# Order of the weight transfers in an expert loop: gate n+1 issued behind up n and down n instead of ahead of them

## The edit

The loop of `rest_of_pass` issues up n, down n and gate n+1 in this order, where it issued gate n+1, up n, down n. The waits, slots and transfers stay the same ones, and the last pairs, which stood outside the loop, are folded into it. There the order was already up 14, down 14, gate 15, up 15, down 15.

```diff
             def rest_of_pass(first):
 
-                with sp.Fori(0, PAIRS // 2 - 2) as j:
+                with sp.Fori(0, PAIRS // 2 - 1) as j:
                     for o in (1, 2):
                         n = 2 * j + o
+                        up_down_of(n, first + n)
                         gate_of(n + 1, (o + 1) % 2, first + n)
-                        up_down_of(n, first + n)
-                n = PAIRS - 3
-                gate_of(n + 1, 0, first + n)
-                up_down_of(n, first + n)
-                up_down_of(n + 1, first + n + 1)
-                gate_of(n + 2, 1, first + n + 1)
-                up_down_of(n + 2, first + n + 2)
+                up_down_of(PAIRS - 1, first + PAIRS - 1)
```

## What the kernel has to compute

```python
D_MODEL = 1024; SEQ = 256; MOE_EXPERTS = 32; MOE_HIDDEN = 512
...
def hierarchical_moe(hn, w_rg, b_rg, w_re, b_re, w_e_gate, w_e_up, w_e_down):
    ...
    comb = jnp.sum(jax.nn.one_hot(gid, MOE_EXPERTS, ...) * wts[..., None], axis=1)
    out = jnp.zeros_like(t)
    for e in range(MOE_EXPERTS):
        hid = jax.nn.silu(t @ w_e_gate[e]) * (t @ w_e_up[e])
        out = out + comb[:, e:e + 1] * (hid @ w_e_down[e])
    return out.reshape(b, l, d)
```

## Where the time went without the edit

| what | value |
|---|---|
| median of 3 runs | 1057.51 us (1057.22 to 1057.65) |
| profiled execution: own time, span | 1058.74 us, 1057.0 us |
| TensorE busy, share of the span | 955.9 us, 90% |
| mean granted TensorE clock | 0.960 |
| share of the chain that ended last: TensorE, DMA | 61%, 12% |
| DMA rate, page's slices of 26.4 us from 608 to 1004 us | 421 to 422 GB/s in nearly all |
| TensorE's waits for `up_b` weights, 650 to 1057 us | 18.5 us in 9 waits |

### Its profile

The page is one execution under the profiler, slowest core; times in us unless marked ns, Lnnn a source line. Parts: engine busy times, 40 slices in busy tenths (PEclk is TensorE's granted clock), DMA queues, the critical chain, the costliest instruction groups (busy, mean ns, idle before and its releaser), DMA issues.

```text
span 1057.0 us, 14518 instructions
## 1 busy us (share of the span) xinstructions
PE 955.9 (90%) x5791; PEld 678.1 (64%) x5791; DVE 474.3 (45%) x863; ACT 303.5 (29%) x505; POOL 160.3 (15%) x133
## 2 busy tenths in 40 slices
PE   3988698999999999989888999998989899898995
PEld 2978698889898999968766443444435344443443
DVE  5589997766576775356447121211112111211213
ACT  4443334665656544334433000000000000000002
POOL 3113534883555000000000000000000000000000
PEclk8998899999999999999997999999999989998998
DMA  9453333334333585549355799999999999999990
GB/s 218 128 160 120 120 121 120 121 120 120 102 99 116 166 235 172 173 147 349 120 199 206 318 421 421 421 421 422 422 422 422 422 422 422 422 422 422 421 400 40
DMA packets 110333, 277.72 MB, mean 263 GB/s; under 512 B 14859, under 2 KB 78387, under 8 KB 85707
## 3 DMA queue, kind: packets, MB, share of 16 engines
q1 hardware_dynamic: 110138, 276.50, 69.3%
q10 hardware_dynamic: 144, 0.52, 0.1%
HBM read 275.96 MB, written 1.05 MB: 262 GB/s over the span
## 4 chain that ended last, share of the span: by engine, by line
PE 61%; DVE 13%; DMA 12%; issue 6%; POOL 4%; ACT 3%; SPq 1%; DVEq 0%; POOLq 0%
PE bank L1796 17%; DMA up_b<-in_w_e_up_dram 11%; PE bank L1442 8%; PE bank L1444 8%; PE bank L1443 8%; PE bank L1826 8%; PE bank L1784 3%; DVE work L1058 3%; POOL work L573 3%; PE bank L1813 2%; ACT hi_w L599 2%; DVE work L1060 2%; DVE lo_w L909 1%; DVE work L1061 1%; POOL ysT L561 1%
## 5 line engine op out<-in xcount | busy, mean ns | idle before, releaser
L1442 PE MATMUL bank<-u_hi,hi_w 128*128 128x256 f32 x624 | 187.3, 300 | 21.3 <-ACT work L656 11.2
L1444 PE MATMUL bank<-u_hi,lo_w 128*128 128x256 f32 x624 | 180.7, 290 | 0.0
L1443 PE MATMUL bank<-u_lo,hi_w 128*128 128x256 f32 x560 | 162.7, 291 | 0.0
L909 DVE TENSOR_TENSOR lo_w<-raw_w,hi_w 128x2048 fp32r<-128x2048 f32 (+1 forms) x57 | 129.9, 2282 | 52.3 <-ACT hi_w L599 52.1
L1442 PEld LDWEIGHTS bank<-u_hi,hi_w 128*128 128x128 f32 x624 | 124.1, 199 | 25.7 <-issue 24.9
L1796 PE MATMUL bank<-up_a,xg 128*64 128x512 f32 x256 | 123.0, 634 | 18.5 <-DMA up_b<-in_w_e_up_dram 18.5
L599 ACT ACTIVATE hi_w<-raw_w 128x2048 fp32r<-128x2048 f32 x68 | 128.3, 1889 | 31.8 <-PE bank L1444 29.1
L1444 PEld LDWEIGHTS bank<-u_hi,lo_w 128*128 128x128 f32 x624 | 124.0, 199 | 0.0
L1826 PE MATMUL bank<-down_a,moe_buf 128*64 128x512 f32 x256 | 115.1, 601 | 9.5 <-DVE xg L1378 7.6
L1796 PE MATMUL bank<-up_b,xg 128*64 128x512 f32 x256 | 123.2, 635 | 0.0
L1826 PE MATMUL bank<-down_b,moe_buf 128*64 128x512 f32 x256 | 115.5, 603 | 0.0
(11 more groups left out here) (319 smaller groups left out, 1836.8 us busy)
## 6 DMA issues: line engine op xcount, KB each, us to landing
raw_w<-in_w_in_dram SPq DMA_DIRECT2D x34, 1024.0 KB, 5.5
up_b<-in_w_e_up_dram SPq DMA_DIRECT2D x32, 1024.0 KB, 22.9
up_a<-in_w_e_up_dram SPq DMA_DIRECT2D x32, 1024.0 KB, 20.9
down_a<-in_w_e_down_dram SPq DMA_DIRECT2D x32, 1024.0 KB, 17.3
down_b<-in_w_e_down_dram SPq DMA_DIRECT2D x32, 1024.0 KB, 19.4
gate_a<-in_w_e_gate_dram SPq DMA_DIRECT2D x16, 1024.0 KB, 18.9
gate_b<-in_w_e_gate_dram SPq DMA_DIRECT2D x16, 1024.0 KB, 20.9
gate_c<-in_w_e_gate_dram SPq DMA_DIRECT2D x16, 1024.0 KB, 20.3
```

What stands on the lines that cost most here:

```text
L909: tt(lo_w[:, m % RING, 0:w], raw_w[:, m % RING, 0:w], hi_w[:, m % HI_RING, 0:w].bitcast(F32), ALU.subtract).then_inc(lo_done, 1)
L1442: mm(dst, left[0], right[0], start=first, stop=False)
L1443: mm(dst, left[0], right[1], start=False, stop=False)
L1444: return mm(dst, left[1], right[0], start=False, stop=last)
```

## A guess before measuring

Bound taken: weight traffic at 421 to 422 GB/s, only the tail TensorE's. Stream end 8.5 us later, less 5.1 us slack, gives 3.4 us; plus 0.9 us for the clock: 1061.8 us, range 1059.0 to 1065.0 us.

## Timing with the edit

The kernel needs nearly the same time, 0.5% more.

The changed kernel takes 1062.52 us (1060.28 to 1065.11), the kernel before, run beside it, 1057.37 us (1055.98 to 1057.65): a ratio of 1.005, 95% interval 1.0035 to 1.0064. It is slower, by about 5.1 us of the medians. The profiled executions are 3.8 us apart in span (1060.8 and 1057.0 us); that of the kernel before, at 1058.74 us, lies 1.4 us above its median.

A forecast was written before the change was run, and what follows sets the result against it.

The forecast's parts named there:

- The restart of the queue: Start of the loop: first request at 597.14 us instead of 589.46 us, so the weight stream ends about 8.5 us later.
- The bound by traffic, 421 to 422 GB/s: Expert stage from about 591 us: the queue moves weights at 421 to 422 GB/s without a gap until about 1029.4 us.
- The arrival of up 15: Tail: with the late stream, weights of up 15 hold TensorE until about 1029.7 us, putting 3.4 us on the end.
- Earlier waits that the order of use shortens give nothing back: TensorE's weight waits before the tail: shortening them gains 0 us, since the traffic sets the pace.
- slack: Second half of up 15 in the kernel before: used 5.1 us after TensorE could see it, subtracted from the 8.5 us.
- The lower clock: Tail: the now frequent waits may lower TensorE's clock, adding 0.9 us.
- The other side: If the stream made up its late start, the tail starts about 5 us sooner: 1052.3 us; chance of faster 0.08.

## Review

### Why the prediction was right, and which step of it was not

**The main cause.** The change takes away the gate transfer that the queue could move while TensorE was still busy with pair 0. The sync engine issues in program order, and the first request is now up 1, which has to wait for TensorE's first use of up 0: it leaves at 596.91 us instead of 589.46 us. Soon after, the queue loses another 1.0 us, since down 1 has to wait for the first use of down 0. The stream of weights, at 422 GB/s without reserve, never makes that up and ends at 1037.5 us instead of 1029.4 us. That a late first request alone is enough to make the kernel slower is shown by the kernel before with its order untouched and only its first request held back by 8.0 us: 1065.5 us against 1058.5 us. That issuing a pair's up and down weights ahead of the next gate doesn't itself cost anything is shown by doing so only from pair 9 on, where the stream starts and ends as before: 1052.7 us against 1058.5 us. The change carries both effects, and the loss outweighs the gain: 1062.5 us against 1057.4 us.

**The restart of the queue, forecast to end the stream 8.5 us late: right.** The stream ends 8.1 us later: 7.45 us for the later first request (forecast: 7.7 us) and 1.0 us for the hole at down 1 (forecast: 1.2 us), less gaps there before (forecast: 0.4 us). The Trainium skill, page "DMA: Bandwidth & Descriptors", section "Anatomy of one DMA — SWDGE (gpsimd) path", says that any wait on a semaphore happens on the issuing sequencer before dispatch, not in the DMA engines; the section is on transfers issued by GpSimd, while here the sync engine issues them. The trace agrees: gate 2, whose slots were free by 589.46 us in the kernel before, left at 610.93 us, behind the waits of up 1 and down 1.

**The bound by traffic, 421 to 422 GB/s: right.** The rate is the same 421 to 422 GB/s in every stretch of 60 us of both kernels while the queue is full. The Trainium skill, page "HBM Reference", section "Specifications (TRN2)", gives about 425 GB/s for a core that streams alone, bounded by its 16 DMA engines; the 422 GB/s measured here agree.

**The arrival of up 15, forecast at about 1029.7 us: right in size.** TensorE took up its second half at 1030.57 us, and the end hangs on it, as forecast. Before, it did so at about 1026.3 us, so the take-up moved by some 4.2 us, and the end by 3.8 us from profile to profile and 5.1 us in the medians; the forecast was 4.3 us.

**"Earlier waits that the order of use shortens give nothing back": wrong.** This is the step that failed, and it hid behind a right sum. The prediction read in the kernel before that TensorE uses up 15 some 5.1 us after its bytes are in, and subtracted that as slack from the stream's delay, as if the kernel before had it in reserve. It hasn't: there the last wait on weights is for up 13, which lies behind gate 14 in the queue; it ends at 966.37 us, and the work behind it takes 90.6 us to the end. With that order kept, a late stream moves this wait one for one and the end nearly so: a first request 8.0 us late ended it 7.9 us later and the kernel 7.0 us later (spans), one 17.4 us late 17.4 us and 17.0 us. The slack becomes usable only because the order of use puts up 13 and down 13 ahead of gate 14, so that TensorE gets further before the last weights land. With the order of use from pair 9 on, the span is 1051.1 us instead of 1057.0 us: 5.9 us given back. The waits for weights are no shorter there in sum (19.4 us instead of 18.5 us), but the last of them is for up 15, with 30.2 us of work behind it. Some 2.9 us of the 5.9 us are clock, by an estimate from the kernel before: behind its last wait 32 matmuls took 9.95 us instead of 7.02 us, and nothing after that made it up. No run separates the two parts. The changed kernel has the same tail as this one, with the second half of up 15 taken up 9.7 us later (1030.57 against 1020.89 us), and ends 9.7 us later.

So the account is: 5.9 us gained by the order, 9.7 us lost because in this order the end hangs on the stream and the stream ended later than with the order of use from pair 9 on; 3.8 us between the profiled executions. By its bytes the stream ended 8.8 us later. By the last slice of 0.25 us that shows any traffic (1039.75 against 1030.0 us) it was 9.75 us: the last transfers of the changed kernel taper off over a longer time, which covers the difference between 8.8 and 9.7 us; why they do stays open.

**The lower clock, 0.9 us: it didn't come.** The longest wait for weights in the changed kernel is 1.3 us, the granted clock from 840 to 900 us is 1.00, and the 16 matmuls of the second half of up 15 took 3.65 us. It was the kernel before that paid: behind each of its four waits of 3.4 to 3.7 us the 32 matmuls took 8.78 to 9.95 us instead of 7.02 us, and the granted clock fell, to a mean of 0.94 in that stretch. Two matmuls of the kernel before, behind its last wait and 6 us later, and the one behind the last wait of the changed kernel (start us, us, what, and the wait in brackets):

```profile
966.37 1.08 PE L1796 MATMUL bank<-up_a,xg 128*64 128x512 f32 x1 [3.70 <-DMA up_b<-in_w_e_up_dram]
...
972.27 0.59 PE L1796 MATMUL bank<-up_a,xg 128*64 128x512 f32 x1
```

```profile
1030.57 0.61 PE L1791 MATMUL bank<-up_a,xg 128*64 128x512 f32 x1 [1.31 <-DMA up_b<-in_w_e_up_dram]
```

The 0.9 us added for the clock happened to stand in for the 0.9 us by which the arrival of up 15 had been put too early; that the sum came out so close is in this part luck.

**The other side, 1052.3 us if the stream made up its late start:** the stream didn't make it up. But the time that this sentence gave is what the kernel takes in the order of use without a late start: 1052.7 us with that order from pair 9 on.

**The first request alone is not the whole of it.** With gate 2 put ahead of up 1 and the order of use from there on, the first request leaves at 589.25 us and the kernel still takes 1060.5 us against 1058.5 us. The queue then empties twice later, for 3.8 and 4.5 us, while it waits for TensorE's use of up 1 and down 1, and the stream ends near 1036.9 us. In these runs the stream stays full through the first pairs where a gate, with its second set of slots, is issued ahead of the two kinds that have only one. So the loss is the time in which the queue has nothing that it may move, wherever in the first pairs that falls.

### What to carry to other kernels

In a queue that one engine fills in program order, a request that must wait for a buffer holds back those behind it whose buffers are free. While the queue is short, issue first what can go at once; once the queue is deep and the traffic sets the pace, issue in the order of use: here, that switch at pair 9 was worth 5.8 us of 1058.5 us, while the order of use from the start cost 5.1 us of 1057.4 us. Slack read at one place of a trace is only slack if the last wait that sets the pace doesn't lie earlier: follow the chain back to its last transfer before subtracting it.

### What was not expected of the hardware

Many short waits went with a full clock, a few long ones did not. In the kernel before, nine waits for weights of 18.5 us in sum came with a mean granted clock of 0.94 to 0.97 in most stretches of 60 us; in the changed kernel, 29 waits of 29.3 us in sum, none over 1.3 us, left the granted clock at 1.00 in every stretch from 600 to 1020 us. There TensorE ran at its upper level, 2.4 GHz, and was the less busy for it: from 840 to 900 us 53.69 instead of 55.19 us for the same work. From 660 to 1000 us the clock of the kernel before fell only behind its four waits of 3.4 to 3.7 us; behind its waits of 1.3 and 1.5 us the matmuls kept their pace (16 of them in 3.65 us). The Trainium skill, page "TensorE: Matmul & The Clock Gate", section "HAM oscillation — how this bites in real kernels", tells of the same thing in one direction, waits for transfers that throttle the clock again; the kernel before agrees with it: from 966.4 to 971.5 us, behind a wait of 3.7 us, its granted clock was 0.50, the lower level. While the traffic sets the pace, 422 GB/s in both kernels, the fuller clock brought nothing; behind the last wait on weights it counts in full. With the order of before and the first request held back by 8.0 us, 32 matmuls there took 8.78 us instead of 9.95 us, and TensorE came to the last up layer only 6.7 us later for a wait that ended 7.9 us later.
